# Attention in a hybrid decoder block: the products of the next head put in slots of this head's loop

### What is the reference?

```python
# MLA_HEADS = 16, MLA_NOPE = 128, MLA_ROPE = 64, MLA_V = 128; ranks 384 (queries) and 256 (keys, values)
q = (rms_norm(c_q, q_norm_gain) @ w_uq).reshape(B, P, MLA_HEADS, MLA_NOPE + MLA_ROPE)
q_nope = q[..., :MLA_NOPE]
q_rope = apply_rope(q[..., MLA_NOPE:], cos[:, None, :], sin[:, None, :])
kv = (rms_norm(c_kv, kv_norm_gain) @ w_ukv).reshape(B, P, MLA_HEADS, MLA_NOPE + MLA_V)
k_nope, v = kv[..., :MLA_NOPE], kv[..., MLA_NOPE:]
k_r = apply_rope(k_rope, cos, sin)
...
s = (jnp.einsum('bhqd,bkhd->bhqk', qn, k_nope) + jnp.einsum('bhqr,bkr->bhqk', qr, k_r)) * MLA_SCALE
s = jnp.where(allowed, s, -jnp.inf)
p = jax.nn.softmax(s, axis=-1).astype(v.dtype)
out = jnp.einsum('bhqk,bhkd->bqhd', p, v)
```

### What was edited?

The queries, keys and values are made head by head and not by pairs. The jobs of head m+1 are spread over the eight slots (two items, four slots each) of head m; only head 0 of each part has its jobs ahead of the loop. The item loop runs on over the head boundaries: the output of item n-1 is always made within item n. The rotated part of the queries is still made for two heads at once, with both products in one bank and two buffers `qr`. `V` becomes two buffers of one head each, so a value product has 128 columns where it had 256, and there are twice as many. ScalarE empties all of the query, key and value jobs but the rotated ones; VectorE had emptied half of them. In the last part all jobs use bank 6. The weights are loaded one head ahead, into two buffers. The rest of the diff drops semaphores that nothing waits for.

```diff
-        V = new3(NBLK + 1, 2 * P)
+        V = [new3(NBLK + 1, P) for _ in range(2)]
...
+        def jobs_of(part, m):
+            nk, nfull = META + TOK * (part + 1), NB * (part + 1)
+            out = [("qr", m // 2)] if m % 2 == 0 else []
+            out += [("qn", None)]
+            out += [("kn", (c, min(512, nk - c))) for c in range(0, nk - META, 512) if nk - c > META]
+            out += [("v", (j, min(4, nfull - j), 0)) for j in range(0, nfull, 4)]
+            if nk % 512 == META:
+                out += [("tail", (nk - META, nfull))]
+            else:
+                j, many, _ = out[-1][1]
+                out[-1] = ("v", (j, many, META))
+            return [(what, arg, i * 8 // len(out)) for i, (what, arg) in enumerate(out)]
...
+                    b = 6 if part == PARTS - 1 or made["all"] % 2 else 2
...
 # TensorE: a pair before
-                    scores(0)
-                    for i in range(1, 2 * NB):
-                        scores(i)
-                        until(in_pair(part, u, 0.4 + 0.15 * (i - 0.5)))
-                        output(i - 1)
-                        until(in_pair(part, u, 0.4 + 0.15 * i))
-                    until(in_pair(part, u, 0.4 + 0.15 * 3.5))
-                    output(2 * NB - 1)
-                    until(in_pair(part, u, 1))
 # TensorE: after
+                    if what == "v":
+                        j, many, rest = arg
+                        for t in range(many + (rest > 0)):
+                            r, c = (P if t < many else rest), P * (j + t)
+                            last = product(wide(b)[0:r, P * t:P * t + P], lambda i: ckvn[:, i, c:c + r],
+                                           lambda i: w[:, QT + KVT + i, :], KVT)
...
+                for what, arg, _, b, at_, _ in JOBS[part, 0]:
+                    job(0, what, arg, b, at_)
+                for n in range(NB * MH + 1):
+                    if n < NB * MH:
+                        scores(n)
+                        jobs(n, 0)
+                    until(in_item(part, n, 1))
+                    turn(n - 1, 0)
+                    jobs(n, 1)
+                    until(in_item(part, n, 2))
+                    turn(n - 1, 1)
+                    values(n - 1, 0)
+                    jobs(n, 2)
+                    until(in_item(part, n, 3))
+                    turn(n - 1, 2)
+                    values(n - 1, 1)
+                    values(n - 1, 2)
+                    jobs(n, 3)
+                    until(in_item(part, n, 4))
...
 # VectorE: after
+                        dve.reduce_max(smx[:, i:i + 1], PS[:, 0:nk], AX).then_inc(sem["mx"], 1)
+                        dve.wait_ge(sem["mx"], N + 1)
+                        ts(smx[:, 2 + i:3 + i], smx[:, i:i + 1], -SCALE, None, ALU.mult).then_inc(sem["ngm"], 1)
+                        rotates(n, 0)
+                    until(in_item(part, n, 1))
+                    if n < NB * MH:
+                        dve.wait_ge(sem["exp"], N + 1)
...
+                        ts(PR[i][:, 0:nk], PR[i][:, 0:nk], smx[:, 6 + i:7 + i], 1.0, ALU.mult, ALU.mult
+                           ).then_inc(sem["pn"], 1)
+                    copy_turned(n - 1, 0)
```

More of the change, by code:

```diff
@@ L230, in build_program @@
         cqn = new3(QT, TOK)
-        wuq = new4(QT, 4, P)
-        wukv = new4(KVT, 4, P)
+        wh = [new3(QT + 2 * KVT, P) for _ in range(2)]
+        wr = new4(QT, 2, P)
         attend = top[0]
@@ L243, in build_program @@
         qn = [new(TOK) for _ in range(2)]
-        qr, qra, qrb = (new(TOK) for _ in range(3))
+        qr = [new(TOK) for _ in range(2)]
+        qra, qrb = (new(TOK) for _ in range(2))
         kn = [new(KEYS) for _ in range(2)]
-        V = new3(NBLK + 1, 2 * P)
+        V = [new3(NBLK + 1, P) for _ in range(2)]
         PR = [new(KEYS) for _ in range(2)]
@@ L288, in build_program @@
         block = ctx.enter_context(nc.Block())
[L290 to L311, removed]
-                for c in range(0, len(tiles), 4):
[L313 to L316, removed]
@@ L318, in bank_groups @@
-        def bank_groups(part, b):
-            return sum(g[1] == b for here in groups_of(part) for g in here)
+        def jobs_of(part, m):
[10 more added lines that the diff above has]
+            return [(what, arg, i * 8 // len(out)) for i, (what, arg) in enumerate(out)]
@@ new lines, in build_program @@
+        JOBS, ITEMS, made, turned = {}, {}, {6: 0, 2: 0, "all": 0}, {3: 0, 4: 0}
+        for part in range(PARTS):
+            for m in range(MH):
+                JOBS[part, m] = []
+                for what, arg, slot in jobs_of(part, m):
+                    b = 6 if part == PARTS - 1 or made["all"] % 2 else 2
+                    JOBS[part, m].append((what, arg, slot, b, made[b], made["all"]))
+                    made[b] += 1
+                    made["all"] += 1
+                JOBS[part, m, "done"] = dict(made)
+            for n in range(NB * MH):
+                ITEMS[part, n] = []
+                tiles = list(range(NB * part + n % NB + 2))
+                for c in range(0, len(tiles), 4):
+                    bk = 3 + sum(turned.values()) % 2
+                    ITEMS[part, n].append((tiles[c:c + 4], bk, turned[bk]))
+                    turned[bk] += 1
@@ L321, in keys_of, with jobs_at @@
+        def jobs_at(part, n, k):
+            m = n // NB + 1
+            return [j for j in JOBS.get((part, m), ()) if j[2] == 4 * (n % NB) + k]
         def keys_of(part, b):
@@ L329, in cols, with in_item @@
             return slice(P * b, P * b + P)
[L331 to L335, removed]
+        def in_item(part, n, k):
+            return goal(part, "attend", (n + k / 4) / (NB * MH))
         @block.sync
@@ L369, in _ @@
                 end_stage(sp, 6 * part)
-                sp.dma_start(wuq, a["wuq"][0]).then_inc(sem["wuq_in"], 16)
-                sp.dma_start(wukv, a["wukv"][0]).then_inc(sem["wukv_in"], 16)
+                sp.dma_start(wr, a["wr"][0]).then_inc(sem["wr_in"], 16)
+                sp.dma_start(wh[0], a["wh"][0]).then_inc(sem["wh0_in"], 16)
+                sp.dma_start(wh[1], a["wh"][1]).then_inc(sem["wh1_in"], 16)
                 end_stage(sp, 6 * part + 1)
[L373 to L377, removed]
+                for m in range(2, MH):
+                    if m % 2 == 0:
+                        sp.wait_ge(sem["jb"], JOBS[part, m - 2][0][5] + 1)
+                        sp.dma_start(wr, a["wr"][m // 2]).then_inc(sem["wr_in"], 16)
+                    sp.wait_ge(sem["jb"], JOBS[part, m - 2, "done"]["all"])
+                    sp.dma_start(wh[m % 2], a["wh"][m]).then_inc(sem[f"wh{m % 2}_in"], 16)
                 end_stage(sp, 6 * part + 2)
@@ L682, in _, with job @@
-                for u in range(8):
-                    pair(u)
+                def job(m, what, arg, b, k):
+                    M = MH * part + m
+                    w = wh[m % 2]
+                    pe.wait_ge(sem[f"e{b}"], k)
+                    if what == "qr":
+                        pe.wait_ge(sem["wr_in"], 16 * (8 * part + arg) + 16)
+                        for z in range(2):
+                            last = product(wide(b)[:, TOK * z:TOK * z + TOK], lambda i: wr[:, i, z, :],
+                                           lambda i: cqn[:, i, :], QT)
+                    else:
+                        pe.wait_ge(sem[f"wh{m % 2}_in"], 16 * (M // 2) + 16)
+                    if what == "qn":
+                        last = product(bank(b), lambda i: w[:, i, :], lambda i: cqn[:, i, :], QT)
+                    if what == "kn":
+                        c, n_ = arg
+                        last = product(wide(b)[:, 0:n_], lambda i: w[:, QT + i, :], lambda i: ckvn[:, i, c:c + n_], KVT)
+                    if what == "v":
[4 more added lines that the diff above has]
+                                           lambda i: w[:, QT + KVT + i, :], KVT)
+                    if what == "tail":
+                        c, j = arg
+                        product(wide(b)[:, 0:META], lambda i: w[:, QT + i, :], lambda i: ckvn[:, i, c:c + META], KVT)
+                        last = product(wide(b)[0:META, P:2 * P], lambda i: ckvn[:, i, c:c + META],
+                                       lambda i: w[:, QT + KVT + i, :], KVT)
+                    last.then_inc(sem["jb"], 1)
@@ new lines, in jobs, with scores @@
+                def jobs(n, k):
+                    for what, arg, _, b, at_, _ in jobs_at(part, n, k):
+                        job(n // NB + 1, what, arg, b, at_)
+                def scores(n):
+                    m, b = divmod(n, NB)
+                    e = m % 2
+                    nk = keys_of(part, b)
+                    q = qr[m // 2 % 2]
+                    pe.wait_ge(sem["exp"], NB * MH * part + n)
+                    for x in (6, 2):
+                        pe.wait_ge(sem[f"e{x}"], JOBS[part, m, "done"][x])
+                    for c in range(0, nk, 512):
+                        w_ = min(512, nk - c)
```

(162 more changed lines are left out.)

114 lines of the change are left out of this document (3 added, 111 removed).

### What did one profiled run look like?

The page is one execution under the profiler, slowest core; times in us unless marked ns, Lnnn a source line. Parts: engine busy times, 40 slices in busy tenths (PEclk is TensorE's granted clock), DMA queues, the critical chain, the costliest instruction groups (busy, mean ns, idle before and its releaser), DMA issues. The chain is left out here.

```text
span 5578.0 us, 49937 instructions
## 1 busy us (share of the span) xinstructions
PE 4564.3 (82%) x18708; PEld 2741.1 (49%) x18708; DVE 2636.2 (47%) x6301; ACT 593.9 (11%) x1286; POOL 2167.6 (39%) x2052
## 2 busy tenths in 40 slices
PE   8988976988889667999989768999999865666667
PEld 7865855765556335654546436655555641000001
DVE  2422047553433486654443396644453377445420
ACT  1111011111110000111110101111111010000000
POOL 0000000121225354454445333344445525777766
PEclk8977988676669877988989878899899986566679
DMA  4201431443349787777779776776668957999998
GB/s 142 104 29 38 143 148 63 165 155 121 117 150 376 278 312 269 292 273 248 255 263 364 302 241 240 274 266 235 235 243 305 378 184 267 376 405 408 409 384 350
DMA packets 362689, 1367.40 MB, mean 245 GB/s; under 512 B 40400, under 2 KB 44752, under 8 KB 355024
## 3 DMA queue, kind: packets, MB, share of 16 engines
q0 software_dynamic: 294912, 1073.87, 52.5%
q1 hardware_dynamic: 66384, 286.14, 13.8%
q10 hardware_dynamic: 1152, 4.19, 0.2%
HBM read 1359.85 MB, written 4.19 MB: 245 GB/s over the span
## 5 line engine op out<-in xcount | busy, mean ns | idle before, releaser
L408 PE MATMUL PS<-ARENA 128*128 128x256 f32 (+6 forms) x15184 | 3695.0, 489 | 905.1 <-DMA ARENA<-in_v,ARENA 468.7
L408 PEld LDWEIGHTS PS<-ARENA 128*128 128x128 f32 (+3 forms) x15184 | 2187.4, 188 | 2292.0 <-DMA ARENA<-in_v,ARENA 1065.2
L1443 POOL DMA_INDIRECT ARENA<-in_u,ARENA x1024 | 1081.3, 1056 | 2892.1 <-DVE ARENA L980 1876.8
L980 DVE CUSTOM_DVE_ANT_0 ARENA<-ARENA 128x1024 f32<-128x1024 f32 x1024 | 1234.4, 1220 | 407.8 <-DMA ARENA<-in_u,ARENA 400.6
L1453 POOL DMA_INDIRECT ARENA<-in_v,ARENA x1024 | 1086.1, 1061 | 500.7 <-issue 256.0
L743 ACT ACTIVATE ARENA<-PS 128x256 f32<-128x256 f32 (+6 forms) x672 | 278.4, 424 | 3313.5 <-PE PS L408 3217.7
L1263 DVE TENSOR_REDUCE ARENA<-PS 128x1 f32<-128x144 f32 (+7 forms) x128 | 99.2, 775 | 539.4 <-PE PS L408 539.3
L408 PE MATMUL PS<-krT,ARENA 64*128 64x512 f32 (+3 forms) x448 | 248.3, 641 | 0.0
L408 PE MATMUL PS<-ARENA,ckvn 128*128 128x256 f32 (+1 forms) x768 | 176.9, 382 | 0.0
L1151 DVE SCALAR_TENSOR_TENSOR ARENA<-ARENA,PS 128x128 f32<-128x128 f32 x192 | 66.9, 349 | 231.5 <-PE PS L408 229.1
L408 PE MATMUL PS<-ckvn,ARENA 128*128 128x512 f32 (+2 forms) x512 | 163.0, 461 | 5.4 <-ACT ARENA L743 5.4
(11 more groups left out here) (145 smaller groups left out, 1883.1 us busy)
## 6 DMA issues: line engine op xcount, KB each, us to landing
ARENA<-in_whg SPq DMA_DIRECT2D x144, 512.0 KB, 3.7
ARENA<-in_wmix SPq DMA_DIRECT2D x96, 512.0 KB, 6.5
ARENA<-in_wmix SPq DMA_DIRECT2D x32, 1024.0 KB, 6.1
ARENA<-in_wpq SPq DMA_DIRECT2D x64, 512.0 KB, 3.9
ARENA<-in_wuq SPq DMA_DIRECT2D x32, 768.0 KB, 5.9
ARENA<-in_wukv SPq DMA_DIRECT2D x32, 512.0 KB, 7.3
ARENA<-in_wout SPq DMA_DIRECT2D x8, 2048.0 KB, 10.2
ARENA<-in_u,ARENA POOLq DMA_INDIRECT x1024, 6.3
```

What stands on the lines that cost most here:

```text
L408: return pe.matmul(out, lhsT, rhs, start=start, stop=stop, skip_group_check=True)
L980: dve.tensor_tensor_reduce(UR[slot], UR[slot], HB2[B // NB % 2][:, B % NB, :], 1.0, 0.0, ALU.mult, ALU.add, GA[B % 2][:, k:k + 1]).then_in ...
L1443: pool.indirect_dma_start(UR[n % NU], None, a["u"], bass.IndirectOffsetOnAxis(ap=EIDX2[part % 2][:, B % NB, k:k + 1], axis=0)).then_inc(go ...
```

### How long did it take before?

| what | before |
|---|---|
| time, median of 3 runs | 5559.74 us (5558.05 to 5591.05) |
| time of the profiled execution | 5579.86 us |
| its span in the profile | 5578.0 us |
| TensorE busy | 4564.3 us (82%) |
| VectorE busy | 2636.2 us (47%) |
| GpSimd busy | 2167.6 us (39%) |
| ScalarE busy | 593.9 us (11%) |
| mean DMA rate | 245 GB/s |
| granted TensorE clock, mean over the span | 0.816 of full speed |

### What was predicted before the run?

TensorE was taken to bound the four attend stages; savings of 53, about 85, about 35 and about 45 us, together about 215, took 5560 to 5345 us, between 5230 and 5480.

### What happened to the run time?

Run time went down by 3.2%.

| what | before | after |
|---|---|---|
| time, median of 4 runs each | 5565.65 us (5558.05 to 5591.05) | 5388.92 us (5372.31 to 5411.08) |
| ratio | | 0.9677, 95% interval 0.9626 to 0.9729 |
| span of the profiled execution | 5578.0 us | 5398.0 us |
| granted TensorE clock over the span | 0.816 | 0.850 |

A forecast was written before the change was run, and what follows sets the result against it.

The forecast's parts named there:

- a gap costs its own length and then a stretch at half clock: Attend, a pair's second scores: TensorE waits 2.53 us, and 3 us later two records take 2.07 us instead of 1.12.
- the exponential's wait at a pair's start goes because of what lies between two scores: Attend, each pair's start: TensorE's 2.53 us wait for the exponential goes, since outputs and jobs lie between two scores.
- most waits for a copied transpose get work in front: Attend stages: work moved into TensorE's bubbles stands ahead of most waits for copied transposes; no separate size given.
- what would make the change slower: Attend: VectorE copies transposes after the next item's exponential and scaling, TensorE waits in every item; about 5620 us, slower chance 0.07.
- The sizes by part: Attend, parts 0 to 3: savings of 53, about 85, about 35 and about 45 us, together about 215 us.
- The value products of half the width: Attend: part 3's 256 records of 226 ns become 512 at 135 ns, 11 us more; 28 us more over the parts.
- the rest keeps its time: Stages outside attend and the token tail: quotas and times stay as they were.

### Why was the prediction right, and which terms were off?

**The main cause.** The change is faster because TensorE does its matmuls at a higher granted clock in the stretches of `latent` and `attend`, and the jobs put between the steps of each item are what brings this while the waits for copied transposes stay small enough. Of 170 us gained in these stretches, 149 us is matmul time at a higher clock and 21 us idle time.

Two runs on the kernel before show that the clock lost behind a wait is a cost by itself. With 216 filler products where TensorE waits for the exponential at each pair's start, no wait of the computation gets shorter, yet the clock of parts 2 and 3 rises from 0.91 to 1.00 and 5564.5 us become 5438.9. The same number of products in the midst of the queries, keys and values leaves the clock of these parts and costs time (5599.7 against 5577.9 us).

Three runs on the changed kernel show which part of it does it. With its jobs interleaved but the loop broken at each pair of heads it took 5388.3 us, the same as the whole change. With VectorE's copy of an item's first transposed group put ahead of the scaling it took 5320.4 us. With that copy and the loop continuous, but each head's jobs in one block, it took 5572.4 us against 5577.9 before. Between the last two TensorE's busy time in the four stretches differs by 138 us, though the matmul records are as many, and its idle time by 128 us: the interleaved jobs hold the clock and fill waits for copies, about half and half. (In the last part the two also differ in the bank of the jobs, and everywhere in one wait ahead of the block.) The continuous loop alone did take TensorE's waits for the exponential away and 70 us off its busy time, but its waits for copied transposes grew from 87 to 197 us.

**That a gap costs its own length and then a stretch at half clock.** Right for the wait at a pair's start, by the runs with filler. In the kernel before, two records of 512 columns take 1.12 us ahead of the half-clock stretch and 2.07 us in it. The Trainium skill, in "TensorE: Matmul & The Clock Gate", section "Part 1: The HAM clock gate", says that the clock has two levels, half and full, and that half is the default which activity lifts. The two durations agree with the two levels; that half is the default, no run here shows.

**That the exponential's wait at a pair's start goes because of what lies between two scores.** Right. At a head's second scores in part 3 the changed kernel waits for nothing, where 2.53 us stood before. Over the whole of part 3, idle time that ends with ScalarE's helper line, which runs the exponential, falls from 22.9 to 2.4 us.

**That most waits for a copied transpose get work in front.** This step failed for parts 0 and 1. VectorE's copy of the first transposed group had moved behind the wait for the next exponential and the scaling. In part 1 TensorE waits up to 2.5 us for it in spite of the jobs, and idle time there grew by 4.6 us where some 30 us less was forecast; in part 0 it grew by 9.9 us. The prediction had named this order as what would make the change slower, and set it at nothing in its own sum. With the copy back ahead of the scaling the changed kernel took 5320.4 us, 68 us less; that run's part 0 saves 43 us on the kernel before and its part 1 saves 101.

**The sizes by part.** Forecast 53, 85, 35 and 45 us; measured 7.6, 63.6, 57.2 and 41.6. The first two do not follow from the clocks and idle times that the prediction gives with them: busy time scaled from 0.72 to 0.88 with 15 us idle saves 69 us in part 0, and from 0.66 to 0.83 with 30 us idle 114 us in part 1, and the wider value products take back less than 10 us of either. By its own terms the total was some 250 us, so that 215 lies nearer to the measured 177 is in part luck. Part 0 was sized at a clock of 0.88 and came to 0.81, with the waits just told. Part 1's clock, 0.83, was as forecast; the idle time, 57.8 us and not 30, was not. Part 2 gave more than was forecast: its clock rose from 0.91 to 0.98 and TensorE's idle time halved, from 41.7 to 21.5 us. That made up for some of what parts 0 and 1 lacked: 215 us was forecast and 177 us measured.

**The value products of half the width.** A record of 128 columns takes 127 ns in a dense run, where 135 was estimated, and one of 256 columns 226 ns. Over the four parts' 20 tiles of 128 tokens that is 1280 x 0.127 - 640 x 0.226 = 18 us more at full clock, not 28. They were not changed alone in any run.

**That the rest keeps its time.** Right to within 10 us of the 180 in the spans: the stages outside these windows took 3657.3 us before and 3647.3 us after. The token tail behind part 3, 1323.0 and 1331.8 us, has a DMA share of 0.91 in both kernels and gave nothing.

**Left open.** ScalarE emptying all jobs but the rotated ones was not undone alone, nor was the new place of ScalarE's first copy behind the exponential, nor the token work in four places of an item and not in two. Nor is it known why the loop broken at pairs runs part 0 in 264.5 us, 33 us less than the change, at a clock of 0.89.

### What carries over to other kernels?

Where the granted clock of a stage is below 1, look for the waits ahead of the slow records: filling a wait of 2.5 us in each of 8 pairs with work of no use was worth 36 us in a stretch of 630, though the waits themselves were 20 us and none of them got shorter. Filler products at the wait are a quick test of what closing it would bring, and the same filler elsewhere is the control. When work is moved into such a gap, check the order of the engines that empty PSUM as well, and compare idle time and busy time apart, since the one can eat what the other gains: a copy that stands behind a wait for the next step opens a new gap, here one of 2.40 us in spite of the interleaved jobs.

### What did the runs show of the hardware?

Work of no use made the kernel faster: 8 x (4 + 6 + 8 + 9) = 216 products of 128 columns took 2.1% off the time (ratio 0.9788). A pair's other gaps in part 3, of 1.25 us and less but for a single one of 1.52, did not bring the clock down in that run (1.00 over the whole window), while the one of 2.53 us did in the kernel before. In part 1 of the kernel before the clock fell behind a smaller gap, as TensorE's timeline there shows:

```profile
1492.53 2.08 PE L408 MATMUL PS<-ARENA 128*128 128x512 f32 x2 [1.57 <-ACT ARENA L743]
...
1500.30 4.00 PE L408 MATMUL PS<-ARENA 128*128 128x128 f32 x10 [0.73 <-ACT ARENA L889]
...
1509.25 4.80 PE L408 MATMUL PS<-ARENA 128*128 128x128 f32 x12 [1.53 <-DVE ARENA L1254]
1513.98 2.07 PE L408 MATMUL PS<-krT,ARENA 64*128 64x512 f32 x2
```

Gaps of 1.57, 0.73 and 1.53 us follow each other here, two records of 512 columns take 2.07 or 2.08 us in all of these rows (the two of 400 columns ahead of the first gap had taken 0.94 us, those at 1504.23 take 1.70), and the clock of the window is 0.67. The filler brought it to 0.79, the change to 0.83 and the change with the copy put back to 0.89.

The length of a gap alone does not say whether the clock falls. TensorE in part 3 of the changed kernel:

```profile
4005.82 3.52 PE L415 MATMUL PS<-ARENA 128*128 128x128 f32 x20
...
4031.25 1.16 PE L415 MATMUL PS<-ARENA 128*128 128x128 f32 x8 [1.00 <-ACT ARENA L910]
...
4033.44 6.64 PE L415 MATMUL PS<-ARENA 128*128 128x128 f32 x20 [0.93 <-DVE ARENA L1274]
...
4049.03 3.21 PE L415 MATMUL PS<-ARENA 128*128 128x128 f32 x24 [2.39 <-DVE ARENA L1274]
```

Behind gaps of 1.00 and 0.93 us, 20 records take 6.64 us that took 3.52 where nothing had been waited for; behind one of 2.39 us, 24 records take 3.21 us, 134 ns each, as dense ones at full clock do.
